# Hybrid encoder layer on eight cores: k rotated by pairs of blocks, latent copies moved forward, and first tiles of the up- and down-projection started in the stage ahead

**Profiler page.** How to read it: one execution, slowest core, us unless ns; L and a number is a source line. 1 busy time by engine, 2 the same in 40 slices (tenths; PEclk the granted TensorE clock), 3 DMA queues, 4 the chain that set the end, 5 groups by cost and what they waited for, 6 DMA issues and landing times.

```text
span 2205.9 us, 27211 instructions; the slowest of 8 cores (2199.5 to 2205.9 us)
## 1 busy us (share of the span) xinstructions
PE 1863.2 (84%) x9056; PEld 822.5 (37%) x9056; DVE 1478.5 (67%) x1379; ACT 1281.3 (58%) x1369; POOL 374.7 (17%) x636
## 2 busy tenths in 40 slices
PE   3665369999989999989976552799999899999998
PEld 1322133333444444434433221333334444444443
DVE  2779864555778899843346898555558699898222
ACT  3589659999445444421156985799984444444011
POOL 3600032000311111111054000400003111111100
PEclk8878689999999999999988776999999999999999
DMA  8300030000645544449341001200018355432632
GB/s 218 42 1 0 9 51 8 1 1 1 180 155 58 58 53 39 39 72 231 114 158 23 0 1 29 39 1 1 1 37 238 79 58 58 48 38 27 147 115 96
DMA packets 132888, 139.11 MB, mean 63 GB/s; under 512 B 95760, under 2 KB 102544, under 8 KB 132752
## 3 DMA queue, kind: packets, MB, share of 16 engines
q0 software_dynamic: 107648, 47.07, 18.2%
q1 hardware_dynamic: 25104, 90.31, 12.4%
HBM read 148.76 MB, written 33.55 MB: 83 GB/s over the span
## 4 chain that ended last, share of the span: by engine, by line
PE 44%; DVE 24%; issue 16%; ACT 11%; POOL 3%; DMA 2%; DVEq 1%; ACTq 0%; POOLq 0%
PE ps L569 14%; PE ps L501 11%; PE ps L513 10%; DVE acc L1030 8%; DVE acc L1026 8%; ACT acc L770 2%; ACT sgl L778 2%; DMA w_in_f<-w_in 2%; PE ps L443 2%; DVE h1t L1004 2%; PE ps L412 1%; PE ps L460 1%; PE ps L562 1%; PE ps L482 1%; PE ps L492 1%
## 5 line engine op out<-in xcount | busy, mean ns | idle before, releaser
L562 PE MATMUL ps<-hnT,wupb 128*128 128x512 bf16 x2816 | 611.2, 380 | 2.7 <-ACT hnT L761 2.7
L751 ACT ACTIVATE PT<-ps 128x1536 bf16<-128x1536 f32 x342 | 459.8, 1559 | 5.0 <-PE ps L501 4.8
L562 PEld LDWEIGHTS ps<-hnT,wupb 128*128 128x128 bf16 x2816 | 276.2, 98 | 337.3 <-issue 7.5
L770 ACT ACTIVATE acc<-ps,CST 128x1024 f32<-128x1024 f32 x176 | 211.2, 1200 | 279.1 <-PE ps L562 279.1
L986 DVE RECIPROCAL rden<-ps 64x512 f32<-64x512 f32 x64 | 215.0, 3359 | 213.5 <-PE ps L513 213.5
L501 PE MATMUL ps<-QT,KT 96*128 96x512 bf16 x1024 | 280.2, 382 | 8.0 <-ACT PT L751 4.0
L513 PE MATMUL ps<-PT,VA 128*128 128x512 bf16 x1024 | 279.6, 381 | 0.0
L1026 DVE SCALAR_TENSOR_TENSOR acc<-ps,CST,acc 128x1023 f32<-128x1023 f32 (+1 forms) x176 | 225.2, 1280 | 61.6 <-ACT acc L770 57.2
L1030 DVE SCALAR_TENSOR_TENSOR acc<-ps,CST,acc 128x1023 f32<-128x1023 f32 (+1 forms) x176 | 225.8, 1283 | 18.7 <-DVE acc L1026 0.5
L784 ACT ACTIVATE ysq<-yo 128x1024 bf16<-128x1024 f32 x32 | 33.8, 1057 | 287.0 <-DVE yo L1050 287.0
L569 PE MATMUL ps<-wdbA,actT 128*128 128x512 bf16 x704 | 164.5, 386 | 14.3 <-DVE actT L1039 14.3
(11 more groups left out here) (133 smaller groups left out, 2250.9 us busy)
## 6 DMA issues: line engine op xcount, KB each, us to landing
wupb<-w_up POOLq DMA_DIRECT2D x88, 256.0 KB, 5.5
xt<-x SPq DMA_DIRECT2D x32, 512.0 KB, 10.6
xr<-x SPq DMA_DIRECT2D x32, 512.0 KB, 6.1
out<-h1t SPq DMA_DIRECT2D x32, 512.0 KB, 3.8
hr<-out SPq DMA_DIRECT2D x32, 512.0 KB, 4.6
out<-yo SPq DMA_DIRECT2D x32, 512.0 KB, 2.9
wdbA<-w_down POOLq DMA_DIRECT2D x22, 256.0 KB, 6.9
wdbB<-w_down POOLq DMA_DIRECT2D x22, 256.0 KB, 14.5
```

Of the source, the lines that this page charges most:

```text
L562: i = e.matmul(bank(part * 4 + t), wupb[j % 2][:, k, part * 128:(part + 1) * 128], hnT[:, k, t * 512:(t + 1) * 512], start=k == 0, stop=k ...
L751: e.activation(out=PT[u % 3][:, 0:n, :], in_=PS[:, 3 * (u % 2):3 * (u % 2) + n, :], func=AF.Exp).then_inc(*EXPD.tick(s, u))
L770: i = e.activation(out=acc[part][:, hf * HT:(hf + 1) * HT].rearrange("p (a b) -> p a b", a=2), in_=PS[:, part * 4 + hf * 2:part * 4 + hf * ...
```

**Starting point.**

- median of 3 runs: 2209.29 us (2208.72 to 2210.87)
- profiled execution, slowest core: 2207.62 us
- span of the profile on that core: 2205.9 us
- mean granted TensorE clock, by core: 0.928 to 0.932
- TensorE busy: 1863.2 us, 84%
- VectorE busy: 1478.5 us, 67%
- ScalarE busy: 1281.3 us, 58%
- GpSimd busy: 374.7 us, 17%
- token part, first and second sequence: about 45 to 115 us, 1122 to 1197 us
- up-projection starts, first sequence: 649.06 us
- down-projection starts, first sequence: 961.49 us

**Reference program.**

```python
# per sequence: x [2048, 1024]
proj = rms_norm(x, g) @ w_in                  # 1440 columns: lru_x, lru_g, q_lat, kv_lat, k_rope
xc = depthwise_conv(lru_x, width 4)
h_sum = rg_lru(xc, forward) + rg_lru(xc, backward)
y_lru = gelu(lru_g) * h_sum
q = rms_norm(q_lat) @ w_uq                    # 8 heads, 64 + 32 rotated
k_nope, v = rms_norm(kv_lat) @ w_ukv
k_pe = apply_rope(k_rope, cos, sin)           # 32 columns, shared by the heads
y_mla = attention(q, [k_nope, k_pe], v)       # dense, 2048 x 2048
h = x + concat(rms_norm(y_lru), rms_norm(y_mla)) @ w_o
u = depthwise_conv(rms_norm(h) @ w_up, width 3)     # 2 x 2816 columns
out = rms_norm(h + (silu(u[:, :2816]) * u[:, 2816:]) @ w_down)
```

**Patch.** On GpSimd `rope_k` handles two blocks in a call instead of one, with its semaphores counted by pairs. On VectorE, in the token loop, the latent copies out of PSUM come first, then the latent normalization, then the normalization of x. On TensorE tile 2 of the first up-projection group is computed after the last block of the output projection, and tiles 0 and 1 ahead of the last block's transposes. The down-projection's first two blocks wait for `actT` of the first 11 groups and for PSUM, and no longer for the last `actT`.

```diff
@@ -419,7 +419,7 @@
                 for b in range(2):
                     n = 2 * q + b
                     e.wait_ge(*CLAT.at(s, n))
-                    e.wait_ge(*KST.at(s, n))
+                    e.wait_ge(*KST.at(s, q))
                     for c in range(3):
                         e.transpose(pb[:, c * 256 + b * 128:c * 256 + (b + 1) * 128], clat[:, n % 4, c * 128:(c + 1) * 128], IDENT[:, :])
                     i = e.transpose(pb[0:96, 768 + b * 128:768 + (b + 1) * 128], kst[:, n % 8, :], IDENT[:, :])
@@ -547,21 +547,25 @@
                     i = e.transpose(bank16(7)[:, c * 128:(c + 1) * 128], hn[blk % 2][:, c * 128:(c + 1) * 128], IDENT[:, :])
                 i.then_inc(*HTP.tick(s, blk))
 
+            def up_tile(s, j, part, t):
+                if j > 0:
+                    if t == 0:
+                        e.wait_ge(*UCB.at(s, j - 1, part, 0))
+                    elif t == 1:
+                        e.wait_ge(*UCA.at(s, j - 1, part, 1))
+                    elif t == 2:
+                        e.wait_ge(*UCB.at(s, j - 1, part, 1))
+                for k in range(8):
+                    i = e.matmul(bank(part * 4 + t), wupb[j % 2][:, k, part * 128:(part + 1) * 128], hnT[:, k, t * 512:(t + 1) * 512], start=k == 0, stop=k == 7)
+                if t % 2:
+                    i.then_inc(*UPM.tick(s, j, part, t // 2))
+
             def up_mm(s, j):
                 e.wait_ge(*WUP[j % 2].at(s, j, 1))
                 for part in range(2):
                     for t in range(4):
-                        if j > 0:
-                            if t == 0:
-                                e.wait_ge(*UCB.at(s, j - 1, part, 0))
-                            elif t == 1:
-                                e.wait_ge(*UCA.at(s, j - 1, part, 1))
-                            elif t == 2:
-                                e.wait_ge(*UCB.at(s, j - 1, part, 1))
-                        for k in range(8):
-                            i = e.matmul(bank(part * 4 + t), wupb[j % 2][:, k, part * 128:(part + 1) * 128], hnT[:, k, t * 512:(t + 1) * 512], start=k == 0, stop=k == 7)
-                        if t % 2:
-                            i.then_inc(*UPM.tick(s, j, part, t // 2))
+                        if j > 0 or part > 0 or t == 3:
+                            up_tile(s, j, part, t)
 
             def down_mm(s, blk, n, first, last):
                 for j in range(first, last):
@@ -626,14 +630,25 @@
                     if blk < NB:
                         o_mm(s, blk, 0)
                         o_mm(s, blk, 1)
+                    if blk == NB:
+                        e.wait_ge(*WUP[0].at(s, 0, 1))
+                        e.wait_ge(*HNT.at(s, 11))
+                        up_tile(s, 0, 0, 2)
+                    if blk == NB + 1:
+                        e.wait_ge(*H1.at(s, NB - 1, 0))
+                        up_tile(s, 0, 0, 0)
+                        up_tile(s, 0, 0, 1)
                     if blk >= 2:
                         h_transpose(s, blk - 2)
                 e.wait_ge(*HNT.at(s, NB - 1))
                 for j in range(NJ):
                     up_mm(s, j)
-                e.wait_ge(*ACTD.at(s, NJ - 1))
                 e.wait_ge(*WDA.at(s, NJA - 1))
+                e.wait_ge(*UCB.at(s, NJ - 1, 0, 1))
+                e.wait_ge(*ACTD.at(s, NJA - 1))
                 for blk in range(4):
+                    if blk == 2:
+                        e.wait_ge(*ACTD.at(s, NJ - 1))
                     for n in range(2):
                         down_mm(s, blk, n, 0, NJA)
                 e.wait_ge(*WDB.at(s, NJ - 1))
@@ -663,7 +678,7 @@
                 e.wait_ge(*TOK.at(s, n))
                 if n >= 8:
                     e.wait_ge(*CLAT.at(s, n - 8))
-                    e.wait_ge(*RT1.at(s, n - 8, 1))
+                    e.wait_ge(*RT1.at(s, n // 2 - 4, 1))
                 e.copy(out=lat[n // 4 % 2][:, n % 4, :], in_=bank(6)[:, 0:416]).then_inc(*LAT.tick(s, n))
 
             def lat_square(s, n):
@@ -1077,14 +1092,14 @@
                 for n in range(NB):
                     if n % 2 == 0 and n + 2 < NB:
                         x_evacuate(s, n + 2)
+                    if n >= 6 and n % 2 == 0:
+                        lat_evacuate(s, (n - 6) // 2)
+                    if n >= 4 and n % 2 == 0:
+                        lat_normalize(s, (n - 4) // 2)
                     if n + 4 < NB:
                         x_normalize(s, n + 4)
                     if n == 3 and s == 0:
                         setup()
-                    if n >= 4 and n % 2 == 0:
-                        lat_normalize(s, (n - 4) // 2)
-                    if n >= 6 and n % 2 == 0:
-                        lat_evacuate(s, (n - 6) // 2)
                     if 12 <= n < 15:
                         lru_tap(s, 0, 0, n - 12)
                 lat_normalize(s, 6)
@@ -1201,23 +1216,23 @@
                 for c in range(8):
                     e.dma_start(out=w_o_b[:, c, :], in_=w_o_d[c * 128:(c + 1) * 128, :]).then_inc(*WO.tick(s, c))
 
-            def rope_k(s, n):
-                kr = lat[n // 4 % 2][:, n % 4, 384:416].rearrange("p (a b) -> p a b", a=2)
-                kd = kst[:, n % 8, :]
-                cosb = CST[:, C_ROPE + n * 32:C_ROPE + n * 32 + 16].unsqueeze(1).to_broadcast([128, 2, 16])
-                sinb = CST[:, C_ROPE + n * 32 + 16:C_ROPE + n * 32 + 32].unsqueeze(1).to_broadcast([128, 2, 16])
-                t1 = rt[:, 0, 0:32].rearrange("p (a b) -> p a b", a=2)
-                t2 = rt[:, 1, 0:32].rearrange("p (a b) -> p a b", a=2)
-                e.wait_ge(*LAT.at(s, n))
-                if n > 0:
-                    e.wait_ge(*KST.at(s, n - 1))
-                e.tensor_tensor(out=t1, in0=kr, in1=cosb, op=ALU.mult).then_inc(*RT1.tick(s, n, 0))
-                e.tensor_tensor(out=t2, in0=kr, in1=sinb, op=ALU.mult).then_inc(*RT1.tick(s, n, 1))
-                e.wait_ge(*RT1.at(s, n, 1))
-                if n >= 8:
-                    e.wait_ge(*TTP.at(s, n // 2 - 4))
-                e.tensor_tensor(out=kd[:, 64:80], in0=t1[:, 0, :], in1=t2[:, 1, :], op=ALU.subtract)
-                e.tensor_tensor(out=kd[:, 80:96], in0=t1[:, 1, :], in1=t2[:, 0, :], op=ALU.add).then_inc(*KST.tick(s, n))
+            def rope_k(s, q):
+                n = 2 * q
+                kr = lat[n // 4 % 2][:, n % 4:n % 4 + 2, 384:416].rearrange("p b (a c) -> p b a c", a=2)
+                kd = kst[:, n % 8:n % 8 + 2, :]
+                tab = CST[:, C_ROPE + n * 32:C_ROPE + n * 32 + 64].rearrange("p (b a c) -> p b a c", b=2, a=2)
+                t1 = rt[:, 0, :].rearrange("p (b a c) -> p b a c", b=2, a=2)
+                t2 = rt[:, 1, :].rearrange("p (b a c) -> p b a c", b=2, a=2)
+                e.wait_ge(*LAT.at(s, n + 1))
+                if q > 0:
+                    e.wait_ge(*KST.at(s, q - 1))
+                e.tensor_tensor(out=t1, in0=kr, in1=tab[:, :, 0:1, :].to_broadcast([128, 2, 2, 16]), op=ALU.mult).then_inc(*RT1.tick(s, q, 0))
+                e.tensor_tensor(out=t2, in0=kr, in1=tab[:, :, 1:2, :].to_broadcast([128, 2, 2, 16]), op=ALU.mult).then_inc(*RT1.tick(s, q, 1))
+                e.wait_ge(*RT1.at(s, q, 1))
+                if q >= 4:
+                    e.wait_ge(*TTP.at(s, q - 4))
+                e.tensor_tensor(out=kd[:, :, 64:80], in0=t1[:, :, 0, :], in1=t2[:, :, 1, :], op=ALU.subtract)
+                e.tensor_tensor(out=kd[:, :, 80:96], in0=t1[:, :, 1, :], in1=t2[:, :, 0, :], op=ALU.add).then_inc(*KST.tick(s, q))
 
             def rope_q(s, blk):
                 q, t1, t2 = qst[blk % 2], qt1[blk % 2], qt2[blk % 2]
@@ -1274,7 +1289,8 @@
                 for n in range(NB):
                     if n + 5 < NB:
                         x_rstd(s, n + 5)
-                    rope_k(s, n)
+                    if n % 2 == 1:
+                        rope_k(s, n // 2)
                     if n >= 2 and n % 2 == 0:
                         lat_rstd(s, (n - 2) // 2)
                     if n == 4 and s == 0:
```

**Effect.** Faster: a run takes 0.96% less time than it did.

The changed kernel takes 2187.0 us against 2209.7 us (medians of 20 executions each): ratio 0.9904, 95% interval 0.9888 to 0.9919, so 22.7 us less.

A forecast was written before the change was run, and what follows sets the result against it. It took GpSimd to pace the token part, TensorE the up-projection and the wdbB load to limit the down-projection's gain. Savings of 2 x (5 + 4 + 2) = 22 us gave 2187 us, range 2174 to 2199 us.

The forecast's parts named there:

- Token part, forecast 10 us in two sequences: Token part: rotating k by pairs and VectorE's copies ahead of the normalizations save 5 us in each of two sequences.
- GpSimd's pace: Token part: GpSimd sets the pace, busy 12 to 13 us of each 15 us between 1135 and 1180 us.
- the halving of a saving of about 10 us per sequence on GpSimd to 5 us: Token part: TensorE is busy two thirds of that time and ScalarE gets no shorter, so half counts, 5 us.
- The premise that the calls' cost is nearly all per call: Token part: rope operations on k write 16 or 32 elements, cost nearly all per call; pairs save about 10 us.
- Up-projection, forecast 4 us per sequence: Up-projection: 24 of the first 64 products move into idle time, 5.3 us, less a partly recovered transpose delay: 4 us.
- The step that TensorE hardly stops: Up-projection: from its start TensorE hardly stops, so what it gains goes through to the end.
- the last transposes do come later: Before the up-projection: last transposes stand behind two early tiles, delayed almost 2 us, partly given back by the earlier tap.
- the slow start: Up-projection: its first nine products run at granted clock 0.53 and take 3.44 us.
- Down-projection, forecast 2 us per sequence: Down-projection: first sums no longer wait 6.81 us for the last actT; of 9 us only about 2 us remain.
- the 88 products of the first half would end before wdbB is there: Down-projection: the first half's 88 products end at about 974, so TensorE waits for wdbB and starts again slowly.
- the prediction's own times: Down-projection: first half ends at about 974; wdbB, issued at 955.24, keeps DMA engines busy until about 979.5.
- The way to a slower end: Token part: late rotated k holds up transposes and latent buffers, leaving TensorE at low clock; about 2214 us, slower 0.03.

**Why the prediction was right, and where its parts were not.**

The forecast was 2187 us and the kernel takes 2187.0 us. The total was met partly by luck: two terms that were too small and one that was too large cancel. Stretches are those of core 3 in the two traces.

- **Main cause.** Two things carry the 22.7 us. Rotating k two blocks at a time shortens the token part, from 74.5 to 66.2 us in the second sequence; taking the pairs back alone costs 8.6 us (2195.6 us), less than the 12.1 us of the next point, in part since VectorE's new order still saves a little without them (the second token part takes 71.7 us then). Starting three up-projection tiles ahead of the last transposes saves 5 us per sequence; taking that back alone costs 10.1 us (2197.1 us).
- **Token part, forecast 10 us in two sequences.** It is 12.1 us: 3.8 in the first, whose length differs by 5 us between the cores, and 8.3 in the second. GpSimd's pace was the right reason: with VectorE's old order put back alone the time did not rise (2186.6 us), although TensorE's wait for the latent copies doubled from 6.7 to 13.4 us. The mis-sized step is the halving of a saving of about 10 us per sequence on GpSimd to 5 us, argued from how busy TensorE is. In the second sequence's part the rope calls (the four operations that rotate k) fell by 13.4 us (27.5 to 14.1), GpSimd's whole busy time by 7.8 us (53.1 to 45.3), and the part by 8.3 us: what GpSimd saved in all came through in full. The premise that the calls' cost is nearly all per call holds only for part of it. Summed over the rope calls, what each took beyond the shortest of its kind is 12.8 of the 27.5 us before and 5.1 of the 14.1 us after, most of it in calls that start just behind a normalization of x on VectorE. Those normalizations now lengthen other GpSimd calls: one of the two operations on the latents' mean squares went from 1.6 to 6.1 us in 8 calls.
- **Up-projection, forecast 4 us per sequence.** It is 5.0 and 5.1 us. The step that TensorE hardly stops, so that what it gains passes to the end, was right: the wait ahead of the remaining tiles is 1.35 us as before. The 24 products are 5.2 us at 0.216 us each, and the last transposes do come later, as forecast: from the end of the last product with w_o to the first product behind the last copy it is 10.25 us (636.91 to 647.16) where it was 8.60 us (640.46 to 649.06), 1.65 us more. What the sum left out is the slow start, which it had seen (granted clock 0.53 for the first nine products) but did not count as something to be won: before, 81 products took 19.22 us, about 1.6 us more than at full rate; now the granted clock is 1.00 behind the last copy and the products run at full rate from the first. 5.2 - 1.65 + 1.6 is about 5.1 us.
- **Down-projection, forecast 2 us per sequence.** It is 0.1 and 0.5 us, and with the old wait put back alone the kernel took 2187.4 us, 0.4 us more. The step was right that the 88 products of the first half would end before wdbB is there: TensorE waits 6.79 us at 965 us and then makes 51 products in 13.41 us, about 2.2 us more than at the 0.216 us of full rate (151.9 us for 704). The size was off by 1.5 to 1.9 us. By the prediction's own times the wait would be 5.5 us (974 to 979.5); the end at 979.5 was read from a window in which the DMA engines were half busy, 24.3 us after the first issue, while the load landed 25.2 us after it on that core and 25.1 us on core 3 after the change. Wait and restart, 9.0 us together, took back nearly all of the old wait of 6.81 us and its slow restart of 2.3 us. With the load left out, the second half reading wdbA again, the down-projection takes 151.9 us and the kernel 2165.1 us; that is what the early sums could not reach.
- **The way to a slower end**, that the even block's rotated k comes late and holds up the transposes, did not happen: TensorE waited 1.8 us in the second token part for rotated k, where it had waited 2.4 us.

**What to carry to other kernels.**

Before moving work ahead of a wait, ask which wait ends next: here the sums moved up by 6.8 us met a weight load that could not start earlier, since its buffer is freed by the last product of the stage ahead, and nothing was won on the slowest core. On an engine that sets the pace with calls that are short and many, try fewer calls before another order of its neighbours: here fewer calls were worth 8.6 us, and the order beside them nothing that could be measured. Read the worth from that engine's whole busy time in the stretch, and not from the group of calls that shrinks. Judge such a step on the slowest core: a transfer that cores finish at different times gives the gain to the cores that don't set the time.

**What was not expected of the hardware.**

The load of wdbB, the same 11 transfers on every core, landed 21.4 to 25.2 us after its first issue before the change, and 20.5 to 26.5 us after it, fastest on the core that was ahead (core 0, 21.2 and 20.5 us). Once TensorE waits for it, the cores are 7 to 20 us apart, by execution; before the change they were 6 to 12 us apart, with the old wait put back alone 5 to 9, and without the load 3 to 4. In the three kernels that keep this wait and have another part put back they were 6 to 13 us apart, so the spread is not the same everywhere. That the cores slow each other's loads when they come together was not tried and stays a guess.

A GpSimd rope call on 32 or 64 elements takes 0.24 to 0.47 us, or 1.0 to 1.3 us when a VectorE normalization of x begins just ahead of it. The timeline of the changed kernel on core 3 shows such calls ending 0.1 to 0.2 us behind the normalization:

```profile
1125.52 1.28 DVE L880 SCALAR_TENSOR_TENSOR xn<-xt,STATS,BCM 128x1024 bf16<-128x1024 f32 x1 [0.20 <-POOL STATS L1191]
1125.67 1.32 POOL L1230 TENSOR_TENSOR rt<-lat,CST 128x64 f32<-128x64 f32 x1
...
1127.13 0.25 POOL L1234 TENSOR_TENSOR kst<-rt 128x32 bf16<-128x32 f32 x1
...
1132.56 0.37 POOL L1230 TENSOR_TENSOR rt<-lat,CST 128x64 f32<-128x64 f32 x1
...
1132.67 1.34 DVE L880 SCALAR_TENSOR_TENSOR xn<-xt,STATS,BCM 128x1024 bf16<-128x1024 f32 x1
...
1133.07 1.05 POOL L1234 TENSOR_TENSOR kst<-rt 128x32 bf16<-128x32 f32 x1
```

The normalization reads two tensors from SBUF. The Trainium skill's page "SBUF — State Buffer" (section "SBUF: two separate sides") says that a VectorE instruction with two SBUF inputs and a GpSimd instruction that reads SBUF take turns on one pair of ports, and that whichever starts first keeps it to its end. These rows agree where the normalization starts first: 1.32 us against 0.37 us for the one call, 1.05 against 0.25 us for the other. Where the GpSimd call started first they show little: the normalization that began at 1132.67, with such a call still running to 1132.93, took 1.34 us against 1.28. In the second token part of core 3 there are 15 normalizations; 14 of them lengthened a GpSimd call by more than 0.2 us before (13.6 us in all) and 13 still do (11.3 us), so fewer calls did not shorten GpSimd in proportion.
